# A hybrid encoder layer on one core: the third product of first pairs split, and an earlier order of the front's sums

## The edit

`FP32` loses product 2 (the third) for the attention branch, the output projection and the three parts of the last projection: it is now split in their first pairs. In the front, the sums of squares of blocks one and two stand earlier in TensorE's order, with matching moves on ScalarE and VectorE; the sums over the first group's queries stand 18 matmuls later; and the loads of the gains and the cached keys and values are issued behind the second unit's weight loads.

```diff
--- before.py
+++ after.py
@@ -148,7 +148,7 @@
 PLAIN = PHASE_FIRST[GATE_UP]
 PLAIN_ORDER = ((0, 0, 0), (0, 0, 1), (0, 1, 1), (0, 1, 0), (1, 0, 1), (1, 1, 1), (1, 0, 0), (1, 1, 0))
 PLAIN_BANKS = {(0, 0): 2, (1, 1): 0, (0, 1): 4, (1, 0): 6}
-FP32 = ((0, 1, 2, 3, 4, 5, 6), (2, 3, 4, 5, 6), (2, 3, 4, 5, 6), (0, 2, 3, 4, 5, 6)) + ((2, 3, 4, 5, 6),) * 3
+FP32 = ((0, 1, 2, 3, 4, 5, 6), (3, 4, 5, 6), (3, 4, 5, 6), (0, 2, 3, 4, 5, 6)) + ((3, 4, 5, 6),) * 3
 X_FIRST = tuple(f + (f == PLAIN) for f in PHASE_FIRST[:PHASES])
 BANKS = ((0, 1), (4, 5), (2, 3), (6, 7), (0, 1), (4, 5), (6, 7))
 LOWS = ((0, 1, 2, 3, 4, 5, 6),) * 3 + ((1, 0, 2, 3, 4, 5, 6),) + ((0, 1, 2, 3, 4, 5, 6),) * 3
@@ -668,11 +668,11 @@
                     raw_block(0, 0)
                     sumsq(0)
                     raw_block(0, 1)
+                    sumsq(1)
                     raw_block(0, 2)
-                    sumsq(1)
                     raw_block(1, 0)
+                    sumsq(2)
                     raw_block(1, 1)
-                    sumsq(2)
                     raw_block(1, 2)
                 else:
                     for i in range(2):
@@ -808,7 +808,7 @@
 
                 def each():
                     done[0] += 1
-                    if done[0] == 18:
+                    if done[0] == (18 if g else 36):
                         q_sums(g, late)
                     if done[1] < ASLOTS and done[0] == step_mm(done[1]):
                         if done[1] == 0:
@@ -971,16 +971,16 @@
                 f(wg[:, 0, c * P:(c + 1) * P], wraw[:, 0, c * P:(c + 1) * P], ACT.Identity, scale=vt[:, c, V_G1:V_G1 + 1])\
                     .then_inc(wg01_done[0], 1)
             squares(0)
+            squares(1)
             root(0)
-            squares(1)
+            squares(2)
             rstd_row(0)
-            squares(2)
+            root(1)
             high(0, range(KC))
-            root(1)
             rstd_row(1)
-            high(1, range(0, 6))
+            high(1, range(0, 4))
             root(2)
-            high(1, range(6, KC))
+            high(1, range(4, KC))
             rstd_row(2)
             high(2, range(KC))
 
@@ -1397,9 +1397,9 @@
                 dve.wait_ge(xstd_done, n + 1)
                 V.reciprocal(xstd[:, n, :], xstd[:, n, :]).then_inc(xrec_done, 1)
 
-            def norm(n):
+            def norm(n, chunks):
                 dve.wait_ge(xrow_done, n + 1)
-                for c in range(KC):
+                for c in chunks:
                     i = n * KC + c
                     if i >= 4:
                         dve.wait_ge(xlp_done, i - 3)
@@ -1425,16 +1425,18 @@
             for c in range(KC):
                 V.tensor_scalar(wg[:, 1, c * P:(c + 1) * P], wraw[:, 1, c * P:(c + 1) * P], vt[:, c, V_G1:V_G1 + 1], None, ALU.mult)\
                     .then_inc(wg01_done[1], 1)
+            chunk_sum(1, 0, KC, 2)
             rstd(0)
-            chunk_sum(1, 0, KC, 2)
-            norm(0)
+            norm(0, range(0, 4))
             rstd(1)
+            norm(0, range(4, KC))
             chunk_sum(2, 0, KC, 3)
-            norm(1)
+            norm(1, range(0, 4))
             rstd(2)
+            norm(1, range(4, KC))
             for n in range(NB):
                 scale_raw(0, n, raw_jobs[0][n])
-            norm(2)
+            norm(2, range(KC))
             for n in range(NB):
                 scale_raw(1, n, raw_jobs[1][n])
 
@@ -1910,14 +1912,6 @@
             load_unit(0, 1)
             for n in range(1, NB):
                 sp.dma_start(acc[:, :, blk(n)], x_in[:, :, blk(n)]).then_inc(x_in_s[n], 16)
-            for j in range(2):
-                sp.dma_start(gains[j * HD:(j + 1) * HD, :], turned(small_in[:, C_GAIN:C_SINK])[j]).then_inc(gains_loaded, 16)
-            for j in range(2):
-                sp.dma_start(kt_dram[:, SEQ:SEQ + KV_CACHED].rearrange("(i s a b) t -> s i a b t", i=2, s=2, b=PAIR_ROWS)[j],
-                             kc_in[:, WINDOW - KV_CACHED:WINDOW].rearrange("(i a s b) t -> s i a b t", i=2, s=2, b=PAIR_ROWS)[j])                    .then_inc(kv_stored, 16)
-            sp.dma_start(ks_out[:, 0:WINDOW - DEC], kc_in[:, DEC:WINDOW]).then_inc(kv_stored, 16)
-            sp.dma_start(vs_out[0:WINDOW - DEC, :], vc_in[DEC:WINDOW, :]).then_inc(kv_stored, 16)
-
             for i in range(1, EARLY_N // 2):
                 for u in range(2):
                     if i == 1:
@@ -1925,6 +1919,14 @@
                     else:
                         sp.wait_ge(split_done, 8 * i + 4 * u - 12)
                     load_unit(i, u)
+                if i == 1:
+                    for j in range(2):
+                        sp.dma_start(gains[j * HD:(j + 1) * HD, :], turned(small_in[:, C_GAIN:C_SINK])[j]).then_inc(gains_loaded, 16)
+                    for j in range(2):
+                        sp.dma_start(kt_dram[:, SEQ:SEQ + KV_CACHED].rearrange("(i s a b) t -> s i a b t", i=2, s=2, b=PAIR_ROWS)[j],
+                                     kc_in[:, WINDOW - KV_CACHED:WINDOW].rearrange("(i a s b) t -> s i a b t", i=2, s=2, b=PAIR_ROWS)[j])                    .then_inc(kv_stored, 16)
+                    sp.dma_start(ks_out[:, 0:WINDOW - DEC], kc_in[:, DEC:WINDOW]).then_inc(kv_stored, 16)
+                    sp.dma_start(vs_out[0:WINDOW - DEC, :], vc_in[DEC:WINDOW, :]).then_inc(kv_stored, 16)
                 if i == V_PAIR + 1:
                     sp.wait_ge(unit_done, 2 * V_PAIR)
                     for j in range(2):
```

## What the kernel has to compute

```python
xn = rms_norm(x, attn_norm)
z = xn @ w_in
q, k, v, xl, yg, gl = jnp.split(z, IN_SPLITS, axis=-1)
...
attn_branch = o.reshape(B, T, Q_W) @ w_attn_out
...
lru_branch = (h * jax.nn.gelu(yg)) @ w_lru_out
g_a, g_b = jnp.split(jax.nn.sigmoid(gl), 2, axis=-1)
x = x + (g_a * attn_branch + g_b * lru_branch) @ w_o
gate, up = jnp.split(rms_norm(x, ffn_norm) @ w_gate_up, 2, axis=-1)
x = x + (jax.nn.silu(gate) * up) @ w_down
```

## Where the time went without the edit

| | before |
|---|---|
| median of 3 runs | 1652.7 us |
| the profiled execution: time, span | 1647.17 us, 1645.4 us |
| granted TensorE clock, mean | 0.993 |
| TensorE matmul busy | 1609.9 us (98%) |
| VectorE busy | 1006.5 us (61%) |
| GpSimd busy | 950.2 us (58%) |
| ScalarE busy | 625.5 us (38%) |

### Profiler output for the unedited kernel

How to read it: one execution, slowest core, us unless ns; L and a number is a source line. 1 busy time by engine, 2 the same in 40 slices (tenths; PEclk the granted TensorE clock), 3 DMA queues, 4 the chain that set the end, 5 groups by cost and what they waited for, 6 DMA issues and landing times. The chain is left out here.

```text
span 1645.4 us, 28480 instructions
## 1 busy us (share of the span) xinstructions
PE 1609.9 (98%) x11270; PEld 1532.0 (93%) x11270; DVE 1006.5 (61%) x1718; ACT 625.5 (38%) x1294; POOL 950.2 (58%) x685
## 2 busy tenths in 40 slices
PE   7999999999999999999999999999999999999999
PEld 4899999889989898899899989999999999998998
DVE  6676557855545545768798896333333335868595
ACT  5535552243443525424334443333333334333231
POOL 4545552312313131397868519777777778786876
PEclk9999999999999999999999999999999999999999
DMA  5111123313122140373444312222252222373643
GB/s 186 45 53 65 62 69 104 88 57 115 61 98 65 57 131 32 123 282 138 146 153 147 131 39 91 82 81 81 80 186 79 78 79 77 146 263 131 232 147 147
DMA packets 73033, 182.09 MB, mean 111 GB/s; under 512 B 15093, under 2 KB 26677, under 8 KB 72261
## 3 DMA queue, kind: packets, MB, share of 16 engines
q1 hardware_dynamic: 52228, 160.35, 27.7%
q10 hardware_dynamic: 20672, 19.93, 3.9%
HBM read 131.23 MB, written 49.28 MB: 110 GB/s over the span
## 5 line engine op out<-in xcount | busy, mean ns | idle before, releaser
L610 PE MATMUL bank<-xh,wsh 128*128 128x264 f32 x2170 | 621.2, 286 | 7.6 <-DVE spare L1803 3.7
L610 PE MATMUL bank<-xh,wsl 128*128 128x264 f32 x2170 | 618.4, 285 | 0.0
L610 PE MATMUL bank<-xl,wsh 128*128 128x264 f32 x2170 | 617.5, 285 | 0.0
L610 PEld LDWEIGHTS bank<-xh,wsh 128*128 128x128 f32 x2170 | 409.5, 189 | 10.1 <-issue 6.9
L610 PEld LDWEIGHTS bank<-xl,wsh 128*128 128x128 f32 x2170 | 409.5, 189 | 0.2
L610 PEld LDWEIGHTS bank<-xh,wsl 128*128 128x128 f32 x2170 | 409.5, 189 | 0.0
L610 PE MATMUL bank<-acth,wh 128*128 128x352 f32 x960 | 317.9, 331 | 6.5 <-POOL wl L537 3.6
L610 PE MATMUL bank<-acth,wl 128*128 128x352 f32 x960 | 313.8, 327 | 0.0
L610 PE MATMUL bank<-actl,wh 128*128 128x352 f32 x960 | 312.8, 326 | 0.0
L535 POOL TENSOR_SCALAR wh<-wraw 128x512 fp32r<-128x512 f32 (+1 forms) x100 | 74.1, 741 | 392.0 <-PE bank L610 370.2
L586 POOL TENSOR_TENSOR wsl<-praw,wsh 128x512 fp32r<-128x512 f32 (+1 forms) x157 | 250.1, 1593 | 71.3 <-ACT wsh L1226 71.2
(11 more groups left out here) (179 smaller groups left out, 2305.0 us busy)
## 6 DMA issues: line engine op xcount, KB each, us to landing
praw<-in_weights SPq DMA_DIRECT2D x34, 1024.0 KB, 4.9
wraw<-in_weights SPq DMA_DIRECT2D x52, 512.0 KB, 3.3
h_scratch<-ev SPq DMA_DIRECT2D x44, 264.0 KB, 2.1
acc<-h_scratch SPq DMA_DIRECT2D x4, 2112.0 KB, 12.8
ev<-x_scratch SPq DMA_DIRECT2D x6, 1056.0 KB, 4.9
spare<-x_scratch SPq DMA_DIRECT2D x6, 1056.0 KB, 5.0
praw<-in_weights SPq DMA_DIRECT2D x8, 768.0 KB, 4.9
ta_scratch<-tg ACTq DMA_DIRECT2D x24, 176.0 KB, 1.9
```

The costliest lines, as they stand in the source:

```text
L610: return nc.tensor.matmul(*args, **kw)
```

## Measured

Change in run time: +1.0%.

The kernel after the change takes 1670.3 us (median of 4 runs, 1665.9 to 1672.1) against 1652.3 us before (median of 4): a ratio of 1.0105, 95% interval 1.0084 to 1.0127. It is about 18 us slower, and slower than the whole range of the prediction (1651 to 1666).

A forecast was written before the change was run, and what follows sets the result against it. TensorE was taken to bound the kernel, busy 1609.9 of 1645.4 us. The terms, 14 - 2 - 2 - 2.6 = 7 us slower, gave 1660 us; predicted 1659 us, range 1651 to 1666.

The forecast's parts named there:

- The cheaper product, five times 0.7 us: Third product of the five first pairs: about 2.9 us split against 3.6 plain, 0.7 us saved each.
- New waits in the five first pairs, net 14 us, less 2 recovered: TensorE waits for low copies: net 4.8 us attention, 6.3 output, 1.1 per last-projection part; about 14 us more together.
- Two us recovered later: In the same phases, TensorE's later waits on VectorE and GpSimd shrink behind the delay; 2 us taken back.
- The front, 2 us plus 2.6 us: Front: normalized blocks earlier than their readers, about 2 us less; first group's later query sums lose their 2.6 us wait.
- The sum: Whole kernel: 14 - 2 - 2 - 2.6 = 7 us slower, 1660 us.
- The strongest way to the other side, a faster kernel: VectorE and GpSimd late anyway, half of 14 us returns; front gives all 4.8 us; 1650 us; chance faster 0.13.

## Looking back

### Why the prediction was wrong

The main cause of the measured outcome: a split product needs the high and low copies of its activations, and in the first pairs these come later than TensorE does. TensorE stood still for 25.4 us in five waits (6.6, 11.0, 3.4, 2.8 and 1.6 us) in front of the third product and ran at a lower clock behind four of them (half speed behind the three longest in the profiled execution), which cost about another 9 us; the cheaper products returned 3.3. With that product reading copies that were already there, all else as in the change, the kernel took 1647.7 instead of 1670.3 us; with the waits filled by matmuls that nobody reads, which keep the clock up, it took 1661.2.

Point by point:

- *The cheaper product, five times 0.7 us.* Right: about 3.6 us plain against 2.9 split, 3.3 us in all.
- *New waits in the five first pairs, net 14 us, less 2 recovered.* The mechanism was right, the term was much too small, and this is the step that failed. With the front's part of the change alone the kernel took 1643.3 us, so the five split products cost 27 us and not 12. Two things were missing, worth about 9 and 7 us.
- *First miss, the clock.* The prediction priced the waits as idle time alone. Filling the waits returned 9.1 us. A sign of it stood in the trace of before, right behind the 2.84 us wait for the sum of block two (stretch, ..., granted clock, DMA share, GB/s):

```profile
38.19 1.18 PE L610 MATMUL bank<-xsum,small 128*128 128x352 f32 x2 [2.84 <-DVE xsum L1394]
...
40.00:45.00 5.00, 5.00 (x15) 3.00 (x14) 3.97 (x6) 2.88 (x7) 5.00 (x7) 0.81 0.32 107
```

- *Second miss, the waits' length.* They were read from before as 18.5 us in sum (5.5, 7.6 and three of 1.8); they became 25.4. The prediction took the times at which the copies are made as unchanged, and they moved. (Its 1.8 us also started from 1408.8 us, where the plain product in fact started at 1409.38; the lines of before give 18.0 us in all.) In the first part of the last projection the new weight split of the third product stands ahead of an activation copy in ScalarE's order and waited for GpSimd's weight sum, so the copy behind it came 3.6 us later than before, measured from the phase's first copy:

```profile
1409.58 0.77 ACT L1300 ACTIVATE ev<-ev 128x264 f32<-128x264 f32 x2
1413.82 0.63 ACT L1226 ACTIVATE wsh<-wsum 128x512 fp32r<-128x512 f32 x1 [3.48 <-POOL wsum L582]
1414.36 1.95 ACT L1243 ACTIVATE xh<-acc 128x2112 fp32r<-128x2112 f32 x1
1416.22 0.61 ACT L1226 ACTIVATE wsh<-praw 128x512 fp32r<-128x512 f32 x1
1416.74 0.65 ACT L1287 ACTIVATE ev<-bank 128x264 f32<-128x264 f32 x2
1417.28 3.82 ACT L1243 ACTIVATE xh<-acc 128x2112 fp32r<-128x2112 f32 x2
```

  The third product's own high copy (last row, the first of its two) came 21.6 us after the phase's first copy (1395.72 us), 1.9 more than before (1406.23 - 1386.58). In the attention branch the low copy took 3.14 instead of 2.36 us on VectorE. After the change a GpSimd instruction had started 0.34 us ahead of the copy and ended 0.93 us into it (first row; the copy runs from 763.39 us); before, GpSimd had been idle and started 0.62 us behind the copy's start, and it was GpSimd's instruction that took long, 2.87 us against 1.27 for the next (the copy ran from 769.25 to 771.61):

```profile
763.05 1.27 POOL L586 TENSOR_TENSOR wsl<-praw,wsh 128x512 fp32r<-128x512 f32 x1
...
769.87 2.87 POOL L582 TENSOR_TENSOR wsum<-praw,wsum 128x512 f32<-128x512 f32 x1 [6.90 <-PE bank L610]
772.70 1.27 POOL L582 TENSOR_TENSOR wsum<-praw 128x512 f32<-128x512 f32 x1
```

  The Trainium skill, "SBUF — State Buffer", section "SBUF: two separate sides", says that a VectorE instruction with two inputs in SBUF and a GpSimd instruction that reads SBUF lock a shared port pair against each other, and that the one that starts first holds it to its end. Both pairs of rows agree; no run here isolates it. In the output projection TensorE came 1.9 us earlier and the copy 1.4 us later, both counted from the phase's first copy. How these shifts came about was read from the two traces and not tested one by one.
- *Two us recovered later.* About right in sum: TensorE's idle time behind the front rose by 22.9 us with 25.4 us of new waits. The waits for GpSimd's weight copies fell from 2.6 to 0.7 us, most of it behind the attention branch, but those for VectorE's combining rose from 3.7 to 5.7.
- *The front, 2 us plus 2.6 us.* Right in kind, and half of what the medians show: the front's part alone made the kernel 8 to 9 us faster. The wait for the sum of block two did stay (2.8, then 3.0 us in the changed kernel), the query sums' wait of 2.6 us went, and 2.0 us of waits for normalized blocks went too. Between the profiled executions of before and of the front's part alone, the same matmuls of the recurrent branch start 4.96 us earlier (668.92 for 673.88): 3.4 us of idle time, and the rest close to the 1.7 us that the clock had cost from 35 to 45 us (0.85, then 0.81; now 1.00). At the query sums the clock fell as much without the wait: in both traces TensorE works there through 34 matmuls of two columns, and granted are 0.68 and 0.63 with the wait (before, first two rows) and 0.52 and 0.80 without it (front's part alone; the changed kernel's trace has 0.68 and 0.98). So the removed wait gave back its own length, and no clock that these rows can show:

```profile
320.00:325.00 5.00, 5.00 (x32) 4.97 (x32) 3.72 (x12) 0.73 (x3) 0.00 (x0) 0.68 0.94 214
325.00:330.00 5.00, 5.00 (x23) 5.00 (x22) 0.18 (x2) 1.26 (x2) 0.00 (x0) 0.63 0.07 9
...
320.00:325.00 5.00, 5.00 (x21) 4.97 (x21) 1.92 (x9) 1.99 (x4) 0.00 (x0) 0.52 0.70 111
325.00:330.00 5.00, 5.00 (x27) 5.00 (x27) 0.64 (x3) 0.46 (x1) 0.00 (x0) 0.80 0.10 36
```

  The other 4 us of the medians stand in no trace: the profiled execution of before was itself 5 us below its median. The mean granted clock of the runs was mostly 0.990 to 0.992 before and mostly 0.994 or 0.995 with the front's part alone; where in the kernel the other executions lost it stays open.
- *The sum.* The clock's 9.1 us and the 6.9 us of longer waits add to the prediction's own sum of 1660, the front takes 4.4 more off: 1660 + 9.1 + 6.9 - 4.4 = 1671.6, measured 1670.3. Without either of the two misses the time would have been within the range, 1661.2 us as measured with the waits filled, or some 1663 by this sum with the waits as long as they were read.
- *The strongest way to the other side, a faster kernel.* It supposed that VectorE and GpSimd had been late anyway, so that half of the new waits would come back later. By the two traces 2.5 of 25.4 us came back. In the output projection VectorE is indeed late: with the wait for the copy taken away TensorE waited 4.6 us one product later. But a late VectorE made the split product lose, not gain.

### What to carry to other kernels

A cheaper form of a matmul is worth its saving only if its operands are ready when TensorE arrives; where the dearer form reads its sources directly, its time is cover for the copies. Count a new wait of TensorE twice: as idle time, and as the stretch at a lower clock behind it, here 1.5 to 2.5 us for the waits of 3.4, 6.6 and 11 us. When an instruction is added to an engine's program, look at what stands behind it and what it will wait for itself, not at its own duration alone.

### What was not expected of the hardware

The clock fell behind short waits. After 6.58, 11.03 and 3.39 us of idleness a product of 24 matmuls took about 5.4 us instead of 2.9; after 2.77 us it took 4.5; after 1.60 us (18 matmuls) 2.27 against 2.15, hardly a loss. In the front a wait of 2.84 us had a granted clock of 0.81 behind it, one of 2.34 us (the front's part alone) 1.00; and with the new split products behind the old front the same 6.58 and 3.39 us were followed by products of 4.8 and 4.4 us, so the length of the wait does not fix the loss. Work that nobody needs was worth its time: 182 matmuls in the waits made the kernel 9.1 us faster than idling did.
